# The first expert pass takes its rows from on-chip products with one-hot matrices instead of from a gather

**Profiler page.** The page is one execution under the profiler, slowest core; times in us unless marked ns, Lnnn a source line. Parts: engine busy times, 40 slices in busy tenths (PEclk is TensorE's granted clock), DMA queues, the critical chain, the costliest instruction groups (busy, mean ns, idle before and its releaser), DMA issues.

```text
span 1484.7 us, 19647 instructions
## 1 busy us (share of the span) xinstructions
PE 1428.0 (96%) x7668; PEld 794.8 (54%) x7669; DVE 665.6 (45%) x1368; ACT 398.2 (27%) x934; POOL 73.8 (5%) x105
## 2 busy tenths in 40 slices
PE   5999999999998999999999999999999989999997
PEld 3666666777645343343346675677775433333333
DVE  6588865665634311111266788543332260111115
ACT  3237555100011222122041575430001122112212
POOL 0100000000000010110010000000000000011000
PEclk9999999999998899999999999999999999999999
DMA  9945115243364899999974703310306268999994
GB/s 333 367 171 159 62 66 215 91 118 104 120 262 151 313 412 403 415 429 427 383 273 187 211 22 114 115 43 1 113 0 275 84 265 358 414 402 419 429 425 189
DMA packets 101103, 346.77 MB, mean 234 GB/s; under 512 B 26598, under 2 KB 57430, under 8 KB 83536
## 3 DMA queue, kind: packets, MB, share of 16 engines
q1 hardware_dynamic: 75184, 305.67, 53.2%
q0 software_dynamic: 9040, 31.41, 5.5%
q10 hardware_dynamic: 16784, 8.39, 1.9%
HBM read 331.55 MB, written 21.00 MB: 237 GB/s over the span
## 4 chain that ended last, share of the span: by engine, by line
PE 92%; DVE 3%; ACT 2%; DMA 1%; issue 1%; DVEq 1%; POOLq 0%; ACTq 0%; SPq 0%
PE bank L2419 20%; PE bank L2108 13%; PE bank L2430 10%; PE bank L2038 9%; PE bank L2315 7%; PE bank L2155 7%; PE bank L2194 4%; PE bank L2250 2%; PE bank L2264 2%; PE bank L2223 2%; PE bank L1997 2%; PE bank L2214 2%; PE bank L2091 1%; PE bank L2384 1%; PE bank L1966 1%; PE bank L2255 1%
## 5 line engine op out<-in xcount | busy, mean ns | idle before, releaser
L2419 PE MATMUL bank<-ring,reg_b 128*32 128x512 f32 (+2 forms) x1312 | 269.5, 608 | 1.2 <-ACT reg_b L1207 1.2
L2419 PEld LDWEIGHTS bank<-ring,reg_b 128*32 128x32 f32 (+2 forms) x1312 | 86.9, 126 | 138.2 <-issue 135.7
L2430 PE MATMUL bank<-ring,reg_b 128*32 128x512 f32 (+2 forms) x768 | 141.5, 594 | 1.4 <-ACT reg_b L1219 1.4
L2038 PE MATMUL bank<-ring,hT 128*128 128x256 f32 (+3 forms) x448 | 128.4, 448 | 0.0
L2315 PE MATMUL bank<-ring,reg_b 128*128 128x512 f32 x256 | 113.0, 596 | 0.0
L2155 PE MATMUL bank<-reg_a,ring 128*128 128x512 f32 x256 | 112.7, 593 | 0.0
L1207 ACT ACTIVATE reg_b<-bank,cur 128x128 f32<-128x128 f32 x176 | 64.0, 470 | 161.1 <-PE bank L2384 161.1
L2038 PEld LDWEIGHTS bank<-ring,hT 128*128 128x128 f32 x448 | 84.9, 190 | 41.6 <-issue 14.7
L1830 DVE TENSOR_TENSOR reg_d<-bank,reg_c 128x512 f32<-128x512 f32 x44 | 30.3, 691 | 130.5 <-PE bank L2430 130.4
L2108 PE MATMUL bank<-hT,ring 128*128 128x256 f32 x384 | 88.1, 379 | 0.0
L1816 DVE TENSOR_TENSOR reg_b<-bank,reg_b 128x512 f32<-128x512 f32 x22 | 15.2, 692 | 159.6 <-ACT reg_b L1214 159.6
(11 more groups left out here) (355 smaller groups left out, 1968.0 us busy)
## 6 DMA issues: line engine op xcount, KB each, us to landing
ring<-in_w SPq DMA_DIRECT2D x72, 2048.0 KB, 14.2
ring<-in_w_ada SPq DMA_DIRECT2D x16, 2048.0 KB, 10.8
reg_a<-in_w SPq DMA_DIRECT2D x12, 2048.0 KB, 12.6
hT<-in_w SPq DMA_DIRECT2D x12, 2048.0 KB, 15.5
ring<-in_w_in SPq DMA_DIRECT2D x9, 2048.0 KB, 7.7
ring<-in_w_ada SPq DMA_DIRECT2D x16, 512.0 KB, 9.6
vb<-in_w_ada ACTq DMA_DIRECT2D x16, 512.0 KB, 3.9
ring<-in_w_o SPq DMA_DIRECT2D x4, 2048.0 KB, 9.2
```

The costliest lines, as they stand in the source:

```text
L2038: ins = pe.matmul(bank[z_bank(k)][:, 0:n], hT[:, c, t * P:(t + 1) * P], w[:, c, :], start=c == 0, stop=c == NC - 1)
L2419: ins = pe.matmul(bank[bk][at:at + n, :], xsT[:, p % 2, c, at:at + n], slot(MOE_SLOT[j, m], NC, F)[:, c, :], start=c == 0, stop=c == NC - 1)
L2430: ins = pe.matmul(bank[6 + h][at:at + n, :], uT[:, c, at:at + n], slot(MOE_SLOT[j, 2], 4, D)[:, c, h * 512:(h + 1) * 512], start=c == 0, s ...
```

**Old kernel.**

| | before |
|---|---|
| three runs | 1483.99, 1487.11, 1487.57 us |
| median | 1487.11 us |
| profiled execution | 1486.46 us, span 1484.7 us |
| PE busy | 1428.0 us (96%) |
| DVE, ACT, POOL busy | 665.6, 398.2, 73.8 us |
| DMA | 346.77 MB, mean 234 GB/s |
| mean granted TensorE clock | 0.989 |

**Task.**

```python
h = rms_norm(x, norm2[l]) * (1.0 + sc2) + sh2
scores = sigmoid(h @ w_router)                      # 512 x 16
biased = scores + router_bias
g_sel  = group (of 4) with the largest sum of its two best biased scores
expert = the 2 best experts inside that group       # per token
gw     = scores of those two / their sum
# tokens sorted by expert; for each expert e and its rows xb:
y = (silu(xb @ w1[e]) * (xb @ w3[e])) @ w2[e]       # 1024 -> 512 -> 1024
x = x + g2 * (sum over the two experts of gw * y)
```

**Patch.**

- Blocks 0 to 2 choose their experts during the last two w_o steps, block 3 by itself afterwards (`choose`, `ranks`, `first_tokens` are each run in two parts).
- Pass 0 has no gather. DVE writes for each block a 128x128 matrix of ones and zeros that says which token goes to which row of pass 0; PE multiplies the normalised rows, which still lie in SBUF, with it, which gives the transposed rows; ACT scales and shifts them.
- The rows are stored by chunk of channels (`by_chunk`), with a strided write.
- The table of passes is made inside pass 0's h3 product; the scatter of pass 0 uses it too.
- The next layer's sums are four products of 512 columns inside pass 0 (layer 0 alone), then a trip through DRAM; the products that nothing reads are gone.
- Pass 0: its hidden rows are transposed at once, and half of its down product runs ahead of pass 1's row transposes, half behind them, all ahead of pass 1's up products.

```diff
@@ DVE, w_o steps
-                    if n == 0 and t >= 2:
-                        finish_logits(t - 2)
+                    if k == 4:
+                        finish_logits(0)
...
+                    if k == 6:
+                        first_tokens(0, 0, NT - 1)
...
+                    if k == 5:
+                        copy_partial(2)
+                        v.wait_ge(lg_r, l * NT + 3)
+                        finish_logits(1)
+                        finish_logits(2).then_inc(lg_s, 1)
+                        choose(0, 0, NT - 1)
+                finish_logits(NT - 1).then_inc(lg_s, 1)
+                choose(1, NT - 1, NT)
+                first_tokens(1, NT - 1, NT)
...
+                def first_tokens(part, t0, t1):
+
+                    at, n = STATIC[0], t1 - t0
+                    v.wait_ge(rk_r, l * 2 + part + 1)
...
+                    TT(first_tok[:, t0:t1], first_row[:, 0, t0:t1], first_row[:, 1, t0:t1], ALU.add)
+                    v.drain()
+                    for t in range(t0, t1):
+                        ins = TS(first_hot[:, t, :], iota_b, 1.0, first_tok[:, t:t + 1], ALU.add, ALU.is_equal)
+                    ins.then_inc(hs_s, 1)
...
-                for q in range(2 * NT):
-                    TS(first_slot[:, q, :], iota_b, 1.0, first_row[:, q:q + 1], ALU.add, ALU.is_equal).then_inc(fs_s, 1)
...
-                v.wait_ge(ft_r, l + 1)
-                TS(table_1[:, 0:1], bank[2][:, 0:1], float(SEQ), float(SEQ - 1), ALU.add, ALU.min)
-                TS(table_1[:, 1:2], bank[2][:, 1:2], float(NONE), None, ALU.add).then_inc(ft_s, 1)
@@ GpSimd
-                wait(pool, ft_s, l + 1)
                 wait(pool, x1, l * 8 + 8)
-                gather(0)
...
                 wait(pool, tb_s, l * 2 + 1)
                 for p in range(1, 3):
                     gather(p)
@@ ACT
-                tokens_out(l * TR + TR_X0, 0, 0)
+                for c in range(NC):
+                    if c % 4 == 0:
+                        act.wait_ge(xo_r, l * 2 + c // 4 + 1)
+                    A(xsT[:, 0, c, :], hot_bank(c)[:, c % 4 * P:(c % 4 + 1) * P], ACT.Identity,
+                      scale=scale2(c), bias=shift2(c)).then_inc(xa_s, 1)
@@ PE, after the w_o steps
+                first_tokens(0, 0, NT - 1)
                 x_transposes(NT - 1)
+                for c in range(1, 3):
+                    first_tokens(c, 0, NT - 1)
                 partial_logits(NT - 1)
+                first_tokens(3, 0, NT - 1)
                 logits(NT - 1)
...
-                next_mod(0, 5)
-                unread_products(2)
...
+                for c in range(4, NC):
+                    first_tokens(c, 0, NT - 1)
+                ranks(NT - 1, NT)
+                pe.wait_ge(hs_s, l * 2 + 2)
+                pe.wait_ge(xn_s, l * 2 * NT + NT + NT)
+                for c in range(NC):
+                    ins = first_tokens(c, NT - 1, NT)
+                    if c % 4 == 3:
+                        ins.then_inc(xo_r, 1)
...
-                slot_table(1, first_slot, places_b, fs_s, ft_r)
-                next_mod(5, 2 * NC)
-                unread_products(4)
+                def next_rows_sums():
+
+                    pe.wait_ge(nu_s, l * NX + NX)
+                    for q in range(4):
+                        ins = pe.matmul(bank[7][32 * q:32 * q + 1, :], ones[:, 0:1], nx_acc[:, q * 512:(q + 1) * 512], start=True, stop=True)
+                    ins.then_inc(nm_r, 1)
@@ PE, the passes
-                pe.wait_ge(xg_s[0], l * (16 * gathers(0)) + 16)
-                token_transposes(l * TR + TR_X0, 0, 0)
-                slot_table(PASSES, slot_of, chosen, ds_s, tp_r)
...
+                            if p == 0 and m == 0:
+                                pe.wait_ge(xa_s, l * NC + c + 1)
+                            if p == 0 and m == 1 and c == 0 and l < DEPTH - 1:
+                                next_rows_sums()
+                            if p == 0 and m == 1 and c == 2:
+                                slot_table(PASSES, slot_of, chosen, ds_s, tp_r)
                             ins = up_tiles(p, m, 4 + m, c)
                         ins.then_inc(done, 1)
...
+                    if p == 0:
+                        pe.wait_ge(u_s_s, l * PASSES + 1)
+                        hidden_transposes(0).then_inc(tr_r, 1)
+                        pe.wait_ge(tr_e, g + 1)
+                        if l < DEPTH - 1:
+                            pe.wait_ge(nr_s, l + 1)
+                        down_half(0, 0)
+                        next_tokens(g + 1, 1, 1)
+                        down_half(0, 1)
```

More of the change, by code:

```diff
@@ L48 @@
 ADA_IN = 2
-TR = 62
+TR = 60
 ROUNDS = 16
@@ L118, in gathers @@
 def gathers(b):
-    return (PASSES + 1 - b) // 2
+    return (PASSES - b) // 2
 def scatters(b):
@@ L244, in trunk @@
         warm_e = sb("warm_e", [P, 1])
+        warm_x = sb("warm_x", [P, 2])
         rstd = sb("rstd", [P, NT])
@@ L366, in trunk, with by_chunk @@
         in_pass = reg_f[:, 1152:1152 + 8 * PASSES].rearrange("p (q n) -> p q n", n=PASSES)
+        def by_chunk(row):
+            return row.rearrange("p (c q) -> p q c", c=NC)
         def scale1(c):
@@ L417, in logit_bank, with hot_bank @@
         def logit_bank(t):
-            return bank[2 if t < NT - 1 else 3]
+            return bank[2]
         def wo_bank(k):
-            return bank[4 + k % 4]
+            return bank[4 + (k + 2) % 4]
+        def hot_bank(c):
+            return bank[6 + c // 4]
         c_in_s = sem("identity_and_norms_loaded")
@@ L441, in trunk @@
         nb_s = sem("next_bias_loaded")
+        nr_s = sem("next_mod_rows_ready")
+        nst_s = sem("next_mod_rows_stored")
+        nc_ld = sem("next_mod_columns_loaded")
         nl_s = sem("next_piece_loaded")
@@ L709, in _ @@
                 wait(sp, xn_st, l * 64 + 64)
+                wait(sp, xo_r, l * 2 + 2)
                 load_w1(2, rank[2])
-                wait(sp, xg_s[0], l * (16 * gathers(0)) + 16)
                 wait(sp, lp4_r, l * NT + NT)
@@ L918, in gather @@
                     b = p % 2
[L919 to L922, removed]
+                    if p >= 3:
+                        wait(pool, tr_r, l * TR + (TR_X0 + 3 * (p - 2) - (1 if p > 3 else 0)))
+                    pool.indirect_dma_start(xg[:, b, :], None, xn_d, bass.IndirectOffsetOnAxis(table[:, p:p + 1], 0),
                                             bounds_check=SEQ - 1, oob_is_err=False).then_inc(xg_s[b], 16)
@@ L938, in _ @@
                     gather(p)
+                if l < DEPTH - 1:
+                    wait(pool, nr_s, l + 1)
+                    pool.dma_start(mod_v[l + 1, 0], next_rows[0:P:32, :]).then_inc(nst_s, 16)
+                    wait(pool, nst_s, l * 16 + 16)
+                    pool.dma_start(mod_c[:, :, :], mod_d[l + 1, 0:2 * D].rearrange("(m c p) -> p m c", m=2, c=NC),
+                                   allow_slow_non_contiguous=True).then_inc(nc_ld, 16)
                 wait(pool, tb_s, l * 2 + 2)
@@ L1174, in x_columns, with scores @@
                       ACT.Copy).then_inc(tr_e, 1)
+                def scores(part, t0, t1):
+                    act.wait_ge(lg_s, l * 2 + part + 1)
+                    A(reg_f[:, t0 * E:t1 * E], logit[:, t0:t1, :].rearrange("p t e -> p (t e)"), ACT.Sigmoid).then_inc(sc_s, 1)
                 for t in range(NT):
@@ L1179, in _ @@
                         act.wait_ge(x1, l * 8 + 2 * t + 1)
-                        A(sq_j[:, 0:512], x[:, t, 0:512], ACT.Square, accum_out=ssq_h[:, 0:1]).then_inc(sqh_s, 1)
-                        for k in range(2):
-                            x_columns(t - 1, k)
+                        A(xn[:, t, 0:512], x[:, t, 0:512], ACT.Square, accum_out=ssq_h[:, 0:1]).then_inc(sqh_s, 1)
                         act.wait_ge(x1, l * 8 + 2 * t + 2)
-                        A(sq_j[:, 512:D], x[:, t, 512:D], ACT.Square, accum_out=ssq[:, t:t + 1]).then_inc(sq_s, 1)
+                        A(xn[:, t, 512:D], x[:, t, 512:D], ACT.Square, accum_out=ssq[:, t:t + 1]).then_inc(sq_s, 1)
                         act.wait_ge(tr_e, l * TR + TR_N2 + 2 * t + 1)
@@ L1188, in _ @@
                         act.wait_ge(x1, l * 8 + 2 * (t + 1))
-                        square(l * 2 + 1, t)
+                        if t >= 1:
+                            act.wait_ge(sq_s, (l * 2 + 1) * NT + t)
+                        A(xn[:, t, :], x[:, t, :], ACT.Square, accum_out=ssq[:, t:t + 1]).then_inc(sq_s, 1)
                     root(l * 2 + 1, t)
-                    if t < NT - 2:
+                    if t < NT - 1:
                         for k in range(2):
                             x_columns(t, k)
-                act.wait_ge(lg_s, l + 1)
-                A(reg_f[:, 0:64], logit.rearrange("p t e -> p (t e)"), ACT.Sigmoid).then_inc(sc_s, 1)
+                    if t == NT - 2:
+                        if l:
+                            act.wait_ge(wx_s, 2 * l)
+                        A(warm_x[:, 0:1], ones[:, 0:1], ACT.Sigmoid).then_inc(wx_s, 1)
```

(154 more changed lines are left out.)

102 lines of the change are left out of this document (51 added, 51 removed).

**Forecast.** Between the last w_o and first expert product, a chain across DVE, PE and the gather was taken to set the time: 12 - 5.5 + 2.5 = 9 us gained, less 1 for late loads and gather, giving 1479 us, range 1470 to 1487.

**Outcome.** Run time stayed within half a per cent, up by 0.3%.

| | before | after |
|---|---|---|
| runs | 12 | 12 |
| median, us | 1486.24 | 1490.54 |
| range, us | 1483.7 to 1487.57 | 1487.94 to 1492.4 |
| span of the profiled execution, us | 1484.7 | 1487.7 |

The ratio of after to before is 1.003, with a 95% interval of 1.0022 to 1.0038: the change makes the kernel slower by 4.3 us.

The account below looks back on a forecast made before the run.

Parts of the forecast that it names:

- Pass 0 starts 5 to 6.5 us behind the ranks instead of 11.7, 6 us per layer: Between last w_o and first expert product: one-hot products replace most of the row-number, gather and transpose chain, gaining 12 us in both layers.
- The four products of 512 columns cost 3.5 us, the table 1 us: Added to the path: table, 1 us per layer, and in layer 0 four products at 0.87 us each; minus 5.5 us.
- Half a down product covers the stall for pass 1's rows, and 1 to 1.5 us per layer are gained: Behind pass 0: PE's 0.66 + 2.92 us for pass 1's rows is covered, hidden rows' way is exposed; 2.5 us gained in all.
- The weight stream should follow; its loads move ahead with PE: Weight loads have DMA room in 476 to 484 and 500 to 520 us and mostly wait for PE; 1 us taken off for lateness.
- The strongest way to slower: PE waits for pass 1's gather and then for weights, 5 us per layer, while the clock stays halved; 1492 us: Pass 1's gather runs among weight loads, delaying PE some 5 us per layer, ending about 1492 us; chance of slower overall 0.08.

**Why the prediction was wrong.**

The forecast was 1479 us (1470 to 1487) against a kernel before of 1487; measured were 1490.54 against 1486.24 us.

The main cause: the change starts pass 0 some 5.4 us earlier in each layer, but DVE makes pass 0's hidden rows only at the end of its routing-weight work, at 500.6 us, though PE's products are done at 496.4, and the new order makes PE wait for just these rows. PE stands 4.2 us in layer 0 (3.5 in layer 1), its clock drops to 1.2 GHz, and pass 1's up product, which frees the weight buffers as it reads them, starts 5.4 us later than before in each layer, counted from w_o. So the next weight loads start later too, and PE waits for them near the end of the passes. With nothing changed but the place of the hidden rows in DVE's program, ahead of the rest of the routing weights, the kernel took 1483.06 us: 7.5 us less than the change, and 3.5 us less than the kernel before.

The two parts of the loss can be told apart. With one weight load per layer cut to an eighth, the wait for DVE stays, most of the waits for weights go, and the kernel after takes as long as the kernel before (ratio 0.9997, 0.9986 to 1.0007). So the wait for DVE and what follows from it at once eat the gain of the earlier start, and the late load stream makes the 4.3 us of loss.

Point by point:

- "Pass 0 starts 5 to 6.5 us behind the ranks instead of 11.7, 6 us per layer": held. It starts 5.3 us behind them (475.6 to 480.9), 3.44 us of it for the eight products priced at 1.8 to 3.5. The net gain is 5.4 us per layer, as the last w_o steps, which now hold router work, end later: 487.16 to 480.90 in layer 0, less the 0.9 us by which that execution was ahead at w_o; 1212.39 to 1208.40 in layer 1, with the 1.4 us by which it was behind.
- "The four products of 512 columns cost 3.5 us, the table 1 us": too high. The four took 0.86 us together, the time of one, and the table 0.51. Each writes one row, and each row lies in a strip of 32 rows of its own. The Trainium skill, "TensorEngine Tiling (Array Packing)", section "Key Properties", says that different tiles can run their matmuls in parallel; this trace agrees, with 0.86 us for four.
- "Half a down product covers the stall for pass 1's rows, and 1 to 1.5 us per layer are gained": this step failed, and the sum with it. I priced the hidden rows' way by the operations on it alone and took DVE as free when the h3 product ends. In the kernel before DVE's routing work ended at 494.7, and the h3 product at 503.7, so its order cost nothing; pulled forward by 6 us and with the table moved into it, pass 0 met it. From the start of pass 0 to the start of pass 2 layer 0 takes 48.4 us instead of 43.3: 4.2 of wait for DVE, 0.8 for the hidden rows' transposes and eviction, 1.7 for the down product, whose first half runs mostly at the low clock, 1.4 for sums and table, less 2.4 because pass 0's own up products now run mostly at the full clock, less some 0.6 of smaller terms. And the 2.9 us stall for row evictions only moved from pass 1 to pass 2. By the start of pass 2, 5.1 of the 5.4 us are eaten.
- "The weight stream should follow; its loads move ahead with PE": failed too. With all of the down product ahead of pass 1's up product, the first load that waits for that product went out at 519.02 us instead of 514.57, and the DMA share in 500 to 520 us was 0.49 instead of 0.76. From then on the stream is full (427 GB/s, share 1.01) and late; the slack lasts until pass 8, then PE waits for weights 2.7 us in layer 0 and 1.8 in layer 1. With one 2 MB load per layer cut to an eighth (PE then multiplies partly stale weights) the kernel after took 1485.72 us, 4.8 us less; the kernel before did not change with the same cut (1485.97 against 1485.67 us). So the stream, which did not limit the expert passes before the change, limits them after it.
- "The strongest way to slower: PE waits for pass 1's gather and then for weights, 5 us per layer, while the clock stays halved; 1492 us": the right region, the time is near, the clock did fall (0.61 over 502 to 506 us) and PE did wait for weights; but the first wait is for DVE and not for the gather. The wait for the gather is hidden: with the rows of pass 1 copied early instead of gathered, and nothing else changed, the kernel took 1489.92 us. It shows only once DVE is out of the way: with the hidden rows moved and the early copy together the kernel took 1479.03 us, 4.0 us less than with the hidden rows moved alone. The kernels with the early copy compute pass 1 on the wrong rows, with the same amount of work.
- Putting pass 0's down product back behind pass 1's up product, in the kernel after, gave 1491.21 us. The new order is not the cause by itself: without it PE stands 7.3 us per layer for the gather.

The forecast of 1479 us is what the kernel takes with both waits away, the one for DVE and the one for the gather, but that agreement is partly luck: two errors work against each other, as the sums were priced too high (3.5 us against 0.86) and the moved eviction stall was counted as a gain.

What stays open: how much of the 4.3 us would remain if only the clock did not fall; no run separates the clock from the wait ahead of its fall.

**What to carry to other kernels.**

When a stage is pulled forward, look at what every engine that hands it something is doing at the new time, in program order: work that was harmless behind a late stage is in front of an early one. Put what PE waits for first in DVE's program, and the bookkeeping behind it. And where loads are freed by a product, judge a change by when that product reads its weights: here the stream, at 0.99 of its share from 520 to 740 us, did not make up a start that was 5 us late. The share alone does not tell whether the stream is the limit, for it is 0.99 in that stretch in the kernel before as well; cutting one load did tell.

**What the runs showed of the hardware.**

- The gather of 128 rows (512 KB) took 11.4 us from issue to landing among weight loads, with a second gather issued 1.4 us behind it and a DMA share of 1.00 (492.49 to 503.87, read with the hidden rows moved ahead on DVE). In the kernel before the first gather was issued at 479.47, with the DMA share over 478 to 482 us at 0.17, and PE used its rows at 483.67, 4.2 us later. The Trainium skill, "DMA: Bandwidth & Descriptors", section "Queues, rings and completion order", says that each DMA engine serves the queues it has work for in turn, a packet at a time; the longer time beside a busy queue agrees with that, though no run separates the weight loads from the second gather.
- A stand of 7.3 us, with the stall for row evictions behind it, cost another 2.2 us through the clock: the granted clock was 0.50 until 512 us, and pass 1's up product took 16.08 us after it. It took 13.95 us in the kernel before, where the clock stayed at 1.00 through the stall for row evictions alone, and 13.88 where PE had been busy just before.
